# Axial attention: norm and rotation inside the projection, tables loaded at its end, division of probabilities on GpSimd

**Profile.** How to read it: one execution, slowest core, us unless ns; L and a number is a source line. 1 busy time by engine, 2 the same in 40 slices (tenths; PEclk the granted TensorE clock), 3 DMA queues, 4 the chain that set the end, 5 groups by cost and what they waited for, 6 DMA issues and landing times. The chain is left out here.

```text
span 4151.8 us, 50573 instructions
## 1 busy us (share of the span) xinstructions
PE 3650.8 (88%) x18633; PEld 3077.7 (74%) x18633; DVE 2748.2 (66%) x3226; ACT 1992.6 (48%) x2607; POOL 329.9 (8%) x339
## 2 busy tenths in 40 slices
PE   4999999899974999999999993858799987778998
PEld 2779999868763888888888883746588765667876
DVE  4776666637345999999999996567555234854333
ACT  4533323223124888888888883248322221753222
POOL 0021111100001000000000001020000001100000
PEclk8989999999976999999999997879899998899999
DMA  4342000037226999999999994610356322012321
GB/s 159 104 163 81 1 0 0 16 141 259 102 94 226 365 379 381 383 386 380 380 379 379 379 379 170 213 32 31 104 170 191 103 82 52 31 41 71 102 89 69
DMA packets 264716, 733.57 MB, mean 177 GB/s; under 512 B 35918, under 2 KB 141038, under 8 KB 212086
## 3 DMA queue, kind: packets, MB, share of 16 engines
q1 hardware_dynamic: 250984, 681.45, 45.2%
q0 software_dynamic: 8704, 32.52, 2.3%
q10 hardware_dynamic: 4896, 17.83, 1.1%
HBM read 684.44 MB, written 52.80 MB: 178 GB/s over the span
## 5 line engine op out<-in xcount | busy, mean ns | idle before, releaser
L1977 DVE TENSOR_TENSOR ex_WP_lo<-ex_W,ex_WP_hi 128x2048 fp32r<-128x2048 f32 x408 | 919.2, 2287 | 45.0 <-ACT ex_WP_hi L1902 40.2
L1902 ACT CAST ex_WP_hi<-ex_W 128x2048 fp32r<-128x2048 f32 x408 | 766.3, 1910 | 181.3 <-PE PS L73 180.5
L71 PE MATMUL PS<-ex_WP_hi,ex_xT_hi 128*128 128x512 f32 x1088 | 428.9, 394 | 16.7 <-DVE ex_WP_lo L1977 8.4
L73 PE MATMUL PS<-ex_WP_hi,ex_xT_lo 128*128 128x512 f32 x1088 | 425.9, 391 | 0.0
L72 PE MATMUL PS<-ex_WP_lo,ex_xT_hi 128*128 128x512 f32 x1088 | 425.8, 391 | 0.0
L71 PE MATMUL PS<-lhT_hi,fu_WP_hi 128*128 128x512 f32 x704 | 281.2, 399 | 23.0 <-DVE fu_WP_lo L2639 23.0
L72 PE MATMUL PS<-lhT_lo,fu_WP_hi 128*128 128x512 f32 x704 | 279.0, 396 | 0.0
L73 PE MATMUL PS<-lhT_hi,fu_WP_lo 128*128 128x512 f32 x704 | 278.4, 395 | 0.0
L71 PEld LDWEIGHTS PS<-ex_WP_hi,ex_xT_hi 128*128 128x128 f32 x1088 | 205.7, 189 | 62.3 <-issue 17.4
L73 PEld LDWEIGHTS PS<-ex_WP_hi,ex_xT_lo 128*128 128x128 f32 x1088 | 205.5, 189 | 43.4
L72 PEld LDWEIGHTS PS<-ex_WP_lo,ex_xT_hi 128*128 128x128 f32 x1088 | 205.7, 189 | 40.8
(11 more groups left out here) (548 smaller groups left out, 8289.1 us busy)
## 6 DMA issues: line engine op xcount, KB each, us to landing
ex_W<-in_w_gate SPq DMA_DIRECT2D x136, 1024.0 KB, 7.3
ex_W<-in_w_up SPq DMA_DIRECT2D x136, 1024.0 KB, 7.7
ex_W<-in_w_down SPq DMA_DIRECT2D x136, 1024.0 KB, 8.1
ringb<-in_w_gu SPq DMA_DIRECT2D x88, 512.0 KB, 4.1
ringb<-in_w_mod SPq DMA_DIRECT2D x72, 512.0 KB, 5.2
ringa<-in_w_mod SPq DMA_DIRECT2D x56, 512.0 KB, 5.4
s_ybuf<-x_sb SPq DMA_DIRECT2D x1, 24576.0 KB, 64.8
ringb<-in_w_down SPq DMA_DIRECT2D x44, 512.0 KB, 3.5
```

What stands on the lines that cost most here:

```text
L71: nc.tensor.matmul(out, lhs.hi, rhs.hi, start=start, stop=False)
L73: return nc.tensor.matmul(out, lhs.lo, rhs.hi, start=False, stop=stop)
L1902: nc.scalar.copy(WP.hi[:, c % RP], W[:, c % RAW]).then_inc(s["hi"], 1)
L1977: nc.vector.tensor_tensor(WP.lo[:, c % RP], W[:, c % RAW], WP.hi[:, c % RP].bitcast(F32), ALU.subtract).then_inc(s["lo"][c % RP], 1)
```

**Starting point.**

| Stretch (us from the span's start) | length | PE busy | DVE busy | ACT busy | POOL busy |
|---|---|---|---|---|---|
| axial stage, first layer, 2720 to 2749 | 29 | 0.00 | 25.59 | 2.51 | 15.29 |
| heads' stage, first layer, 2749 to 2767 | 18 | 14.52 | 13.26 | 14.41 | 13.44 |
| attention, first layer, 2767 to 2895 | 128 | 102.64 | 106.24 | 102.00 | 5.63 |
| axial stage, second layer, 3499 to 3527 | 28 | 0.00 | 25.57 | 2.51 | 15.92 |
| heads' stage, second layer, 3527 to 3545 | 18 | 14.57 | 13.09 | 14.41 | 13.33 |
| attention, second layer, 3545 to 3675 | 130 | 104.92 | 107.46 | 103.31 | 5.63 |

**Task.**

```python
def second_block(...):                       # two layers
    h = rms_norm(x, g_attn[l]) * (1 + sc_a) + sh_a
    proj = h @ w_in[l]                       # 512 x 1024 times 1024 x 2048
    qa, ka, va, qb, kb, vb, qc, kc, vc = split_cols(proj, IN_SPLITS)
    ya = neighborhood_attention(qa, ka, va, rpb_na[l])             # 4 heads, bias table
    yb = sliding_window_attention(qb, kb, vb, sink_sw[l], t5_table)  # 6 heads, bias table, sink
    yc = axial_attention(qc, kc, vc, gq_ax[l], gk_ax[l])           # 6 heads, 2 key heads
...
def axial_attention(q, k, v, gq, gk):
    q = apply_axial_rope(rms_norm(q, gq), cos, sin)
    k = apply_axial_rope(rms_norm(k, gk), cos, sin)
    s = einsum(q, k) * scale
    p = softmax(s, axis=-1)                  # exp, divided by the sum of its row
    return einsum(p, v)

def apply_axial_rope(x, cos, sin):
    xr = x.reshape(B, S, H, 2, 2, d // 4)
    x1, x2 = xr[..., 0, :], xr[..., 1, :]
    return stack([x1 * c - x2 * s, x2 * c + x1 * s], axis=-2)
```

**Modification.** The axial stage is gone. Its work is now a side task of the projection, which takes the column chunks in the order 2, 3, 0, 1, so that the axial columns come first: squares and sums at piece 10, the norm and rotation of one block of tokens behind each of pieces 11 to 14. The clearing of the value tiles moves to GpSimd at the projection's start, the small constants (gains, rotation tables, mask, sinks) to its first loads. The bias tables are loaded when its last piece has been split, and the heads' stage waits for them on VectorE at head column 17 and adds the mask there, on VectorE instead of GpSimd. In attention the sinks are there already, and the division of all blocks goes to GpSimd; before, VectorE divided the even blocks and ScalarE the odd ones.

```diff
-def axial_stage(nc, g, name, pj, gq, gk, I, vv, rep_dram, sw_dram, gg_cols):
+class AxialNorm(Side):
+    FIRST = 10
...
+    def pool(self, pool):
+        for v in (self.vv.hi, self.vv.lo):
+            self.nc.gpsimd.memset(v[:, :, :].bitcast(F32), 0.0)
+
+    def act(self, act, p):
+        nc, s = self.nc, self.s
+        if p == self.FIRST:
+            act.wait_ge(s["act"], NT)
+            act.wait_ge(s["dve"], NT)
+            for t in range(NT):
+                if t >= 2:
+                    act.wait_ge(s["xss"], t - 1)
+                nc.scalar.activation(self.sq[:, t % 2], self.x[:, t], ACT.Square).then_inc(s["xsq"], 1)
+        if p == self.FIRST + 1:
+            act.wait_ge(s["xss"], NT)
+            nc.scalar.activation(self.rt[:, :, :], self.ss[:, :, :], ACT.Sqrt, bias=self.g.eps[:, 0:1], scale=1.0 / HD).then_inc(s["xrt"], 1)
+
+    def dve(self, dve, p):
+        nc, s = self.nc, self.s
+        if p == self.FIRST:
+            for t in range(NT):
+                dve.wait_ge(s["xsq"], t + 1)
+                nc.vector.reduce_sum(self.ss[:, t, :], self.sq[:, t % 2], AX.X).then_inc(s["xss"], 1)
+        if p == self.FIRST + 1:
+            dve.wait_ge(s["xrt"], 1)
+            nc.vector.reciprocal(self.rc[:, :, :], self.rt[:, :, :]).then_inc(s["xrc"], 1)
+            dve.wait_ge(s["xrc"], 1)
+        if self.FIRST < p <= self.FIRST + NT:
+            self.tile(dve, p - self.FIRST - 1)
+
+    def tile(self, dve, t):
...
+def load_tables(nc, g, sp, rep_dram, sw_dram):
...
+    for h in range(NA_H):
+        for rl in range(2):
...
+            sp.dma_start(g.natab[rl * GRID_W:(rl + 1) * GRID_W, h], src).then_inc(g.tables, 16)
+    sp.dma_start(g.swtab[:, :, :], bass.AP(sw_dram.tensor, P - 1, [[SW_H * RB - 1, P], [RB, SW_H], [1, 3 * P]])).then_inc(g.tables, 16)
...
 def heads_stage(...):
...
         @blk.vector
         def _(dve):
+            nc.vector.tensor_scalar(small[0][:, :], sk[:, :], -1.0, None, ALU.mult)
+            nc.vector.memset(small[1][:, :], 0.0)
             for c, (kind, i) in enumerate(cols):
+                if c == 17:
+                    dve.wait_ge(g.tables, landed)
+                if 17 <= c < 17 + NA_H:
+                    nc.vector.tensor_tensor(g.natab[:, c - 17], g.natab[:, c - 17], mk[:, None, :].to_broadcast([P, NDR, GRID_W]), ALU.add)
                 dve.wait_ge(s["hi"], c + 1)
...
 def attention_stage(...):
         @blk.gpsimd
         def _(pool):
-            pool.wait_ge(s["nk"], 1)
-            for n in range(NA_H * NT, (NA_H + SW_H) * NT):
-                h = n // NT - NA_H
-                pool.wait_ge(s["ex"], n - 3)
-                nc.gpsimd.tensor_copy(sc[:, n % 4, AT - 1:AT], nk[:, h:h + 1]).then_inc(s["sk"], 1)
+            for n in range(N + 1):
+                if n < N and is_sw(n):
+                    h = n // NT - NA_H
+                    pool.wait_ge(s["ex"], n - 3)
+                    nc.gpsimd.tensor_copy(sc[:, n % 4, AT - 1:AT], nk[:, h:h + 1]).then_inc(s["sk"], 1)
+                if n:
+                    pool.wait_ge(s["rd"], n)
+                    nc.gpsimd.tensor_scalar(score(n - 1), score(n - 1), rd[:, n - 1:n], None, ALU.mult).then_inc(s["na"], 1)
...
         def _(pe):
-                    if m % 2:
-                        pe.wait_ge(s["na"], m // 2 + 1)
-                    else:
-                        pe.wait_ge(s["nd"], m // 2 + 1)
+                    pe.wait_ge(s["na"], m + 1)
...
         def _(act):
-                m = n - 1
-                if 0 <= m < N and m % 2:
-                    act.wait_ge(s["rd"], m + 1)
-                    nc.scalar.mul(score(m), score(m), rd[:, m:m + 1]).then_inc(s["na"], 1)
...
         def _(dve):
-            nc.vector.memset(zero[:, :], 0.0)
-            dve.wait_ge(s["ld"], 16)
-            nc.vector.tensor_scalar(nk[:, :], sk[:, :], -1.0, None, ALU.mult).then_inc(s["nk"], 1)
-            dve.wait_ge(s["nk"], 1)
...
-                    if m % 2 == 0:
-                        dve.wait_ge(s["rd"], m + 1)
-                        nc.vector.tensor_scalar(score(m), score(m), rd[:, m:m + 1], None, ALU.mult).then_inc(s["nd"], 1)
...
+PJ_ORDER = (2, 3, 0, 1)
...
-            axial_stage(nc, g, named("axn"), pj, at("gq_ax_2"), at("gk_ax_2"), I, vv,
-                        scratch.padrep[l], scratch.rbrep, (gg[:, :], vec("g_group_2").rearrange("(k p) -> p k", p=P)))
+            linear_stage(nc, g, named("pj"), lambda k, t: hT[:, k, t * P:(t + 1) * P], KD, NT, IN2 // BANK,
+                         lambda c, t: "act" if t % 2 else "dve", proj_out, mine.pj, extra=extra, side=axial,
+                         last_loads=lambda sp: load_tables(nc, g, sp, scratch.padrep[l], scratch.rbrep))
```

More of the change, by code:

```diff
@@ L1538, in common @@
     g.cleared = ctx.enter_context(nc.semaphore("rows_cleared"))
+    g.tables = ctx.enter_context(nc.semaphore("tables_landed"))
     g.ring = Ring(nc, ctx)
@@ L2152 @@
 NDR = 2 * NA_WIN_R - 2
-def axial_stage(nc, g, name, pj, gq, gk, I, vv, rep_dram, sw_dram, gg_cols):
+class AxialNorm(Side):
+    sems = ["xsq", "xss", "xrt", "xrc", "xn", "xgn", "xr", "xo"]
+    FIRST = 10
     NH = AX_H + KV_H
-    L = 2 * NA_WIN_R - 1
[L2160 to L2231, removed]
@@ new lines, in __init__, with tiles @@
+    def __init__(self, nc, g, pj, vv):
+        self.nc, self.g, self.vv = nc, g, vv
+        self.x = pj[:, :, AX_OFF:AX_OFF + self.NH * HD].rearrange("p t (h d) -> p t h d", d=HD)
+    def tiles(self, st):
+        NH = self.NH
+        self.s = st.s
+        self.sq = st.sb("xsq", [P, 2, NH, HD])
+        self.ss = st.sb("xss", [P, NT, NH])
+        self.rt = st.sb("xrt", [P, NT, NH])
+        self.rc = st.sb("xrc", [P, NT, NH])
+        self.gg = st.sb("xgg", [P, 2, HD])
+        self.cs = st.sb("xcs", [P, NT, 2, 2, HD // 4])
+        self.tmp = st.sb("xtmp", [P, 4, NH, 2, HD // 4])
@@ new lines, in tile @@
+    def tile(self, dve, t):
+        nc, s, x, tmp, gg, NH = self.nc, self.s, self.x, self.tmp, self.gg, self.NH
+        nc.vector.tensor_tensor(x[:, t], x[:, t], self.rc[:, t, :, None].to_broadcast([P, NH, HD]), ALU.mult).then_inc(s["xn"], 1)
+        dve.wait_ge(s["xn"], t + 1)
+        nc.vector.tensor_tensor(x[:, t, 0:AX_H], x[:, t, 0:AX_H], gg[:, 0:1, :].to_broadcast([P, AX_H, HD]), ALU.mult).then_inc(s["xgn"], 1)
+        nc.vector.tensor_tensor(x[:, t, AX_H:], x[:, t, AX_H:], gg[:, 1:2, :].to_broadcast([P, KV_H, HD]), ALU.mult).then_inc(s["xgn"], 1)
+        dve.wait_ge(s["xgn"], 2 * t + 2)
+        if t:
+            dve.wait_ge(s["xo"], 2 * t)
+        v = x[:, t].rearrange("p h (a s d) -> p h a s d", a=2, s=2)
+        x1, x2 = v[:, :, :, 0, :], v[:, :, :, 1, :]
+        for a in range(2):
+            co = self.cs[:, t, 0, a:a + 1, :].to_broadcast([P, NH, HD // 4])
+            si = self.cs[:, t, 1, a:a + 1, :].to_broadcast([P, NH, HD // 4])
+            nc.vector.tensor_tensor(tmp[:, 0, :, a, :], x1[:, :, a, :], co, ALU.mult)
+            nc.vector.tensor_tensor(tmp[:, 1, :, a, :], x2[:, :, a, :], si, ALU.mult)
+            nc.vector.tensor_tensor(tmp[:, 2, :, a, :], x2[:, :, a, :], co, ALU.mult)
+            ins = nc.vector.tensor_tensor(tmp[:, 3, :, a, :], x1[:, :, a, :], si, ALU.mult)
+        ins.then_inc(s["xr"], 1)
+        dve.wait_ge(s["xr"], t + 1)
+        nc.vector.tensor_tensor(x1, tmp[:, 0], tmp[:, 1], ALU.subtract).then_inc(s["xo"], 1)
+        nc.vector.tensor_tensor(x2, tmp[:, 2], tmp[:, 3], ALU.add).then_inc(s["xo"], 1)
@@ new lines, in load_tables @@
+def load_tables(nc, g, sp, rep_dram, sw_dram):
+    L = 2 * NA_WIN_R - 1
+    for h in range(NA_H):
+        for rl in range(2):
+            src = bass.AP(rep_dram.tensor, (h * L + 1 - rl) * P + GRID_W - 1, [[NA_H * L * P - 1, GRID_W], [P, NDR], [1, GRID_W]])
+            sp.dma_start(g.natab[rl * GRID_W:(rl + 1) * GRID_W, h], src).then_inc(g.tables, 16)
+    sp.dma_start(g.swtab[:, :, :], bass.AP(sw_dram.tensor, P - 1, [[SW_H * RB - 1, P], [RB, SW_H], [1, 3 * P]])).then_inc(g.tables, 16)
+TABLE_LOADS = 2 * NA_H + 1
@@ L2270, in value_at, with heads_stage @@
     return 448 + 320 * ((i - NA_H) // KV_H) + 128 * ((i - NA_H) % KV_H)
-def heads_stage(nc, g, name, pj, qs, ks, vv):
+def heads_stage(nc, g, name, pj, qs, ks, vv, landed, mk, sk, small):
     VN, VS, VA = 2 * NA_H * HD, SW_OFF + (SW_H + KV_H) * HD, AX_OFF + (AX_H + KV_H) * HD
@@ L2323, in _ @@
                         nc.scalar.copy(at(vv.hi), src).then_inc(s["vh"], 1)
+        @blk.sync
+        def _(sp):
+            sp.wait_ge(g.tables, landed)
         @blk.vector
         def _(dve):
+            nc.vector.tensor_scalar(small[0][:, :], sk[:, :], -1.0, None, ALU.mult)
+            nc.vector.memset(small[1][:, :], 0.0)
             for c, (kind, i) in enumerate(cols):
+                if c == 17:
+                    dve.wait_ge(g.tables, landed)
+                if 17 <= c < 17 + NA_H:
+                    nc.vector.tensor_tensor(g.natab[:, c - 17], g.natab[:, c - 17], mk[:, None, :].to_broadcast([P, NDR, GRID_W]), ALU.add)
```

(44 more changed lines are left out.)

**Estimate beforehand.** Projection bound by TensorE; attention by VectorE, then TensorE. Stage 56.7 us off, mask 9 us back, sinks 5 us off, leaving about 52 us; attention 20 us more off: 4,072 us, from 4,046 to 4,098 us.

**After the run.** The kernel now needs 1.7% less time.

The kernel after took 4077.93 us (median of four runs, 4068.89 to 4078.76) against 4145.31 us for the kernel before, run beside it (4141.14 to 4149.29). The ratio is 0.9833 with a 95% interval of 0.9814 to 0.9851: 67 us came off. The profiled execution of after took 4077.98 us, its span is 4076.2 us.

What follows compares the result with a forecast made beforehand.

Steps and rivals of the forecast that it cites:

- The stage that left the path: Between projection and heads' transposes: 28.85 and 27.84 us come off, 56.7 us in all, its work hidden beside projection matmuls.
- the early loads: Stage's loads issued after the last weight piece is split, about 20 us before the projection ends, and hidden by it.
- The mask on VectorE and the sinks: Heads' stage: four mask additions of about 1.1 us give back 9 us in all; attention's start: sinks wait goes, 5 us.
- Attention: VectorE has hardly a gap; with divisions on GpSimd, TensorE sets the pace: 0.15 to 0.2 us off each score, 20 us.
- The premise on GpSimd: Attention's division on GpSimd: copy takes 0.61 us, so even an operand read twice as slowly fits a score's 1.6 us.
- The way to slower: Attention: GpSimd's division holds up VectorE, 0.6 us at each of 128 scores, 77 us, about 4,165 us; slower had chance 0.05.

**Why the prediction was right.**

The prediction was 4,072 us, within 4,046 to 4,098 us; measured were 4077.93 us. The main cause was named rightly, one step inside the sum was wrong in its mechanism, one premise in its size, and one effect, the clock behind an idle TensorE, had no term. The terms add up to 72.7 us off, which from the 4142.16 us of before is 4,069 us, 3 us under the time that was named. The timed runs give 67 us off, the stretches of the two traces 74.8 us.

**The stage that left the path is the main cause.** The prediction took the axial stage off whole: 28.85 and 27.84 us, 56.7 us in all, since TensorE idled through it and the projection would hide the work. The traces show 57.8 us less between the projection's start and the heads' first copy. With the norm and rotation alone put back into a stage of their own the kernel took 4118.98 us, 41 us more, 20.5 us in each layer. Beside the matmuls they cost nothing: the projection of the first layer took 107.8 us with them and 109.1 us without, and VectorE still waited 15.20 us for TensorE at its end. So of the 57 us, 41 us are the chain of the norm and rotation, nearly all of it on VectorE, which was on the path only because it had a stage to itself.

**The other 16 us were the way in which the stage was built.** In the kernel before, while GpSimd added the mask to the tables (8.33 us for four additions), four of VectorE's instructions, otherwise of 0.28 to 0.42 us, took 2.15 to 2.17 us each, as long as an addition of GpSimd. In the second layer (8.96 us for the four) they were others, otherwise of 0.42 to 0.69 us, and took 2.27 to 2.55 us. The hold costs 7.4 us in each layer. In the first layer VectorE also waited 1.02 us for the rotation tables. That makes 8.4 and 7.4 us, and by as much the two stages before (28.85 and 27.84 us) were longer than with the norm in its own stage but no addition on GpSimd beside it (20.5 and 20.4 us), where no such instruction took more than 0.69 us. The table loads aren't the cause: GpSimd's additions began only when their tables had landed, and during those loads, up to 2735.4 us, VectorE's multiplies took 0.28 us. The Trainium skill says as much: "SBUF — State Buffer", in "Who interferes with whom", has a VectorE instruction with two inputs in SBUF contend with a GpSimd instruction that reads SBUF, over a port pair that it calls an exclusive lock. The trace agrees, 2.16 us for a multiply of 0.28 us.

**Where the tables are loaded carried nothing.** The prediction counted the early loads among what the projection hides. With the loads put at the start of the heads' stage the kernel took 4078.31 us against 4077.93 us, since VectorE comes to the first addition of the mask about 17 us into that stage and the tables have then just landed.

**The mask on VectorE and the sinks came out 5 us better than the sum that was put down for them, partly by a term that the prediction lacked.** Predicted were 9 us given back in the heads' stage and 5 us gained at the start of attention. The additions took the 1.1 us that were estimated (1.09 us), but the stage grew by only 5.7 us over both layers. Before, TensorE came to the heads' transposes after 30.86 us of idling and was granted a clock of 0.50 for the first four us, its 1.2 GHz level, and the splits behind it waited for it. After, TensorE had idled for 2.07 us and was granted 1.00, its 2.4 GHz level. With the norm and rotation alone put back into a stage TensorE began at 0.50 again, and the heads' stage took 26.2 and 27.5 us with the same additions, against 25.4 us in the kernel after and 22.5 us before. The start of attention gained 7.0 us and not 5: besides the wait of 2.36 us for the sinks, ScalarE's load of the exponential's table (1.28 us) now runs while the first score is still being made (2744.67 us, the score's bias at 2745.94 us); before, it came after the first bias (2776.49 and 2775.71 us).

**Attention: the size was near, by luck, since the step was wrong.** The prediction read from two scores in 3.26 us, with VectorE hardly pausing, that VectorE set the pace, and took 0.15 to 0.2 us off each of 64 blocks, 20 us in all. Its own figures, 3.26 us for two scores and then 1.55 us for one, give only 0.08 us a block. Attention got 15.7 us shorter, but not in the steady blocks: two of them take 3.23 us after and 3.27 us before. TensorE was busy for 11.07 of 11.07 us of such a stretch before, VectorE and ScalarE for 10.76 us each, and TensorE stayed full however the division was shared out. What gave was mostly ScalarE. With VectorE and ScalarE dividing as before the kernel took 4088.73 us, and attention 133.1 and 132.5 us in the two layers. With GpSimd taking over only ScalarE's half it took 4075.60 us, and attention 126.6 us in both. With GpSimd dividing all of it it took 4077.93 us, and attention 124.7 and 124.8 us. So the 0.71 us that left ScalarE made about 6 us a layer. The 0.49 us that left VectorE made about 2 us a layer in the traces, which the times of the two kernels, some microseconds apart from run to run, don't show. ScalarE's part shows at the blocks where ScalarE also copies the outputs of a pair of heads: at one of them the step to the next block fell from 2.97 to 2.16 us.

**The premise on GpSimd was off.** From a copy of 512 columns in 0.61 us the division was put at no more than twice that. It took 1.56 us. That is just under the 1.61 us a block that two steady blocks in 3.23 us make, so it stayed hidden. The "GPSIMD Engine Reference" of the Trainium skill calls operations with one input roughly line-rate, in "4.1 Engine selection"; the copy fits that, the division does not, and the measurement decides.

**The way to slower did not come.** It had GpSimd's division hold up VectorE as the mask's additions did, 0.6 us a score, 77 us in all. VectorE's bias instruction took 0.68 us before and 0.68 us after beside a GpSimd that divided without a break. It reads one input from PSUM. The same section of "SBUF — State Buffer" lets a VectorE instruction with at most one input in SBUF, outside the two-port modes, run undisturbed, and the trace agrees. A small hold did show where GpSimd divided the odd blocks and VectorE the even ones: VectorE's division, from SBUF to SBUF, took 0.60 us (mean of 40) instead of 0.49 us. In the kernel after VectorE has no such division.

What isn't settled: moving the mask's additions alone wasn't tried. In the run with the stage put back the tables and constants were loaded earlier as well, so that the hold is GpSimd's doing rests on the timelines, where the slow instructions begin and end with the additions.

**What to carry to other kernels.**

A stage in which TensorE does nothing costs its whole length, and here TensorE also came out of it at a granted clock of 0.50 for four us. If the data that it needs is ready earlier, its work can be taken into the idle time of the stage before, in pieces behind the splits that feed TensorE; look first at how long the engine that would do it waits there (15.2 us were still left here). Where two engines are both nearly full, don't take one as the pace without looking at the third: test it by moving one engine's share at a time, and read the stretches of the traces, since a gain of 2 us a layer is lost in the spread of the times.

**What the runs showed of the hardware that was not expected.**

GpSimd's multiply by a scalar per partition took 1563, 1244 and 923 ns for 512, 384 and 256 columns: 2.5 ns a column and some 0.28 us besides, by these three. Its copy of 512 columns took 611 ns, and its addition of two inputs of 896 columns 2.19 us (mean of eight, beside VectorE's multiplies).

VectorE's multiplies of 0.28 us grew to 2.16 us beside GpSimd's additions, but its bias and subtract instructions, with an input in PSUM, kept their 0.68 to 0.69 us beside GpSimd's multiplies. Its own multiply by a scalar, from SBUF to SBUF, went from 0.49 to 0.60 us beside them. The memsets of GpSimd (3.51 us each) did not slow VectorE's sums either, which took 2.46 us for four beside them in the kernel before and 2.46 us without them, with the stage put back and the memsets at the projection's start.

TensorE's granted clock was 0.50, the 1.2 GHz level, when it came to the heads' transposes after 30.86 us without work, and in the second layer of the run with the stage put back after 22.5 us. After 2.07 us without work it was 1.00, the 2.4 GHz level.
